# Two early transfers, a softplus and an attention mask moved between the engines of a four-layer transformer stack

### Which function is being tuned?

```python
f_logit = (kvf[..., 2 * FOX_WIDTH:] + b_f).astype(jnp.float32)
c_sh = jnp.cumsum(jax.nn.log_sigmoid(f_logit), axis=1).transpose(0, 2, 1)
x = x + 0.5 * swiglu(rmsnorm(x, ffn_norm[l, 0]), ffn_w_gate_up[l, 0], ffn_w_down[l, 0])
...
logits = logits + c_blk[..., :, None] - logf_cum[:, :, None, :]
logits = jnp.where(causal, logits, NEG_INF_2)
```

### What does the change do?

The two halves of `na_bias` go out on the SP queue, behind the weight chunks 3 and 4, and the constants behind the last chunk of `ev_o`; GpSimd sends neither and no longer waits for the fourth chunk. The exponential of the gates stands ahead of the gated layer, in place of a dummy Silu; the logarithm stays in its second pass (i = 1), and dummy Silus follow the exponential (in the first pass) and the logarithm. The subtraction from the causal mask is done by VectorE in four parts, one in each of the passes i = 2 to 5, which are taken out of its loop.

```diff
+                if isinstance(g, int) and g in (3, 4):
+                    half = NA_H * SLOTS * GRID // 2
+                    cols = slice((g - 3) * half, (g - 2) * half)
+                    sp.dma_start(region(R["na_bias"] + cols.start, half), a["na_bias"][:, cols]
+                                 ).then_inc(bias_in[g - 3], 16)
...
+                if st["name"] == "norm_mlp0":
+                    sp.dma_start(K[:, FIRST:], a["const"][:, FIRST:]).then_inc(consts_in, 16)
...
                             if s == 0 and sums_in(st, i):
-                                act.wait_ge(f_v, 1)
-                                A(f_abs, f_abs, ACT.Exp, scale=-1.0).then_inc(f_a, 1)
                                 act.wait_ge(f_a, 2)
                                 A(f_abs, f_abs, ACT.Ln, bias=1.0).then_inc(f_a, 1)
-                                A(ST[:, 60:61], G[:, 0:1], ACT.Silu)
+                            if st.get("sums") and isinstance(i, int) and i + s == 1:
+                                A(ST[:, 60 + i:61 + i], G[:, 0:1], ACT.Silu)
...
-                    A(ST[:, 60:61], G[:, 0:1], ACT.Silu)
+                    if st.get("sums"):
+                        act.wait_ge(f_v, 1)
+                        A(f_abs, f_abs, ACT.Exp, scale=-1.0).then_inc(f_a, 1)
+                    else:
+                        A(ST[:, 60:61], G[:, 0:1], ACT.Silu)
...
+            def fox_mask(part):
+
+                dve.wait_ge(ck_in, 32)
+                for t, hs in (((0, range(6)), (0, range(6, 8))), ((1, range(3)),), ((1, range(3, 6)),),
+                              ((1, range(6, 8)),))[part]:
+                    n_keys = P * (t + 1)
+                    dst = region(fox_bias_at[hs[0]], len(hs) * FBIAS).rearrange(
+                        "p (h n) -> p h n", n=FBIAS)[:, :, t * P:t * P + n_keys]
+                    ck = region(RB["ck"] + hs[0] * S, len(hs) * S).rearrange(
+                        "p (h n) -> p h n", n=S)[:, :, 0:n_keys]
+                    mask = const("causal")[:, t * S:t * S + n_keys].unsqueeze(1)
+                    last = V.tensor_tensor(dst, mask.to_broadcast([P, len(hs), n_keys]), ck, ALU.subtract)
+                last.then_inc(fox_masked, 1)
...
-                dve.wait_ge(bias_in, 16)
+                dve.wait_ge(bias_in[hs[0] // 4], 16)
...
                         if not (starts(i) and st["raised"]):
                             ahead(g0 + 2 * i + 1, slots[1])
+                        if st.get("sums") and isinstance(i, int) and 2 <= i < 6:
+                            fox_mask(i - 2)
                         dve.wait_ge(chunk_done, g0 + 2 * i + 2)
...
-                    after_first(dve, n // 2, body, 2 if st.get("sums") else 1)
+                    after_first(dve, n // 2, body, 6 if st.get("sums") else 1)
...
-            pool.wait_ge(raw_full[1], 32)
-            pool.dma_start(region(R["na_bias"], NA_H * SLOTS * GRID), a["na_bias"]).then_inc(bias_in, 16)
-            pool.dma_start(K[:, FIRST:], a["const"][:, FIRST:]).then_inc(consts_in, 16)
...
-                    pool.wait_ge(ck_in, 32)
-                    for t in range(TT):
-                        for hs in (range(6), range(6, 8)):
-                            n_keys = P * (t + 1)
-                            dst = region(fox_bias_at[hs[0]], len(hs) * FBIAS).rearrange(
-                                "p (h n) -> p h n", n=FBIAS)[:, :, t * P:t * P + n_keys]
-                            ck = region(RB["ck"] + hs[0] * S, len(hs) * S).rearrange(
-                                "p (h n) -> p h n", n=S)[:, :, 0:n_keys]
-                            mask = const("causal")[:, t * S:t * S + n_keys].unsqueeze(1)
-                            chain.inc(nc.gpsimd.tensor_tensor(
-                                dst, mask.to_broadcast([P, len(hs), n_keys]), ck, ALU.subtract))
-                    pool.wait_ge(pool_chain, chain.value())
+                    pool.wait_ge(fox_masked, 4)
```

More of the change, by code:

```diff
@@ L332, in build_program @@
         f_sum, f_turn, f_col = sem("f_sum"), sem("f_turn"), sem("f_col")
+        fox_masked = sem("fox_masked")
         ck_in = sem("ck_in")
@@ L343, in build_program @@
         conv_done = sem("conv_done")
-        bias_in = sem("bias_in")
+        bias_in = [sem(f"bias_in{i}") for i in range(2)]
         bias_ready = sem("bias_ready")
```

### What does the profiler show before the change?

The page is one execution under the profiler, slowest core; times in us unless marked ns, Lnnn a source line. Parts: engine busy times, 40 slices in busy tenths (PEclk is TensorE's granted clock), DMA queues, the critical chain, the costliest instruction groups (busy, mean ns, idle before and its releaser), DMA issues.

```text
span 1868.6 us, 27514 instructions
## 1 busy us (share of the span) xinstructions
PE 1816.1 (97%) x9739; PEld 1535.8 (82%) x9739; DVE 1209.5 (65%) x1523; ACT 936.1 (50%) x1395; POOL 297.0 (16%) x255
## 2 busy tenths in 40 slices
PE   8899999999999999999999989999999999999998
PEld 6678888888877888888888878888888888778886
DVE  5866745866865665576746756674667656656664
ACT  5455445334356544465545446554554445555543
POOL 1010021211201001110022930002006021020012
PEclk9999999999999999999999999999999999999999
DMA  6336555555421655555555535555555555345553
GB/s 224 124 104 189 181 183 177 180 180 192 169 91 62 195 182 193 189 180 190 191 186 181 185 125 180 191 190 188 180 174 197 185 187 174 112 147 180 191 190 135
DMA packets 215001, 320.30 MB, mean 171 GB/s; under 512 B 6024, under 2 KB 167056, under 8 KB 214672
## 3 DMA queue, kind: packets, MB, share of 16 engines
q1 hardware_dynamic: 213616, 313.45, 50.3%
q0 software_dynamic: 1024, 5.64, 0.8%
q10 hardware_dynamic: 288, 0.23, 0.0%
HBM read 318.24 MB, written 1.06 MB: 171 GB/s over the span
## 4 chain that ended last, share of the span: by engine, by line
PE 91%; DVE 4%; ACT 3%; issue 1%; DMA 1%; POOL 0%; DVEq 0%; SPq 0%; POOLq 0%; ACTq 0%
PE PS L662 25%; PE PS L667 14%; PE PS L669 14%; PE PS L668 14%; PE PS L660 13%; PE PS L656 4%; PE PS L657 2%; PE PS L774 2%; PE PS L809 1%; DVE W_lo L1287 1%; PE PS L792 1%; DMA W_raw<-in_ev_w_in 1%; PE PS L736 1%; ACT U L1107 1%; ACT U L1097 1%
## 5 line engine op out<-in xcount | busy, mean ns | idle before, releaser
L1287 DVE TENSOR_TENSOR W_lo<-W_raw,W_hi 128x1024 fp32r<-128x1024 f32 x598 | 772.6, 1331 | 284.3 <-ACT W_hi L1023 262.8
L662 PE MATMUL PS<-XN,W_hi 128*128 128x512 f32 x2072 | 738.5, 396 | 0.0
L1023 ACT ACTIVATE W_hi<-W_raw 128x1024 fp32r<-128x1024 f32 x598 | 598.6, 1050 | 175.7 <-PE PS L669 115.7
L660 PE MATMUL PS<-XN,W_lo 128*128 128x256 f32 x2072 | 578.4, 279 | 0.0
L662 PEld LDWEIGHTS PS<-XN,W_hi 128*128 128x128 f32 x2072 | 388.8, 188 | 79.9
L660 PEld LDWEIGHTS PS<-XN,W_lo 128*128 128x128 f32 x2072 | 390.6, 189 | 13.6
L1820 POOL TENSOR_TENSOR SX<-U,SX 128x512 fp32r<-128x512 f32 (+1 forms) x98 | 128.7, 1317 | 1132.3 <-ACT SX L1090 1132.3
L667 PE MATMUL PS<-W_hi,SX 128*128 128x512 f32 x780 | 303.8, 390 | 1.7 <-DVE W_lo L1287 1.7
L669 PE MATMUL PS<-W_hi,SX 128*128 128x512 f32 x780 | 303.0, 389 | 0.0
L668 PE MATMUL PS<-W_lo,SX 128*128 128x512 f32 x780 | 303.0, 388 | 0.0
L1036 ACT ACTIVATE T<-PS 128x512 f32<-128x512 f32 x152 | 91.0, 598 | 404.5 <-PE PS L662 404.4
(11 more groups left out here) (168 smaller groups left out, 1528.8 us busy)
## 6 DMA issues: line engine op xcount, KB each, us to landing
W_raw<-in_ffn_w_gate_up SPq DMA_DIRECT2D x88, 1024.0 KB, 5.0
W_raw<-in_mlp_w SPq DMA_DIRECT2D x64, 1024.0 KB, 5.1
W_raw<-in_ffn_w_down SPq DMA_DIRECT2D x44, 1024.0 KB, 4.8
W_raw<-in_od_w_in SPq DMA_DIRECT2D x36, 1024.0 KB, 5.1
W_raw<-in_a_w_in SPq DMA_DIRECT2D x14, 1024.0 KB, 4.9
W_raw<-in_mem_w_kv SPq DMA_DIRECT2D x8, 1024.0 KB, 4.9
W_raw<-in_w_kvf SPq DMA_DIRECT2D x8, 1024.0 KB, 5.3
W_raw<-in_ev_w_in SPq DMA_DIRECT2D x6, 1024.0 KB, 5.5
```

The source lines that it names most:

```text
L660: mm(bank[:, S:], wT(W_lo, slot, k, fb), xn[:, k, 0, :], start=False, stop=False)
L662: last = mm(bank, wT(W_hi, slot, k, fb), both, start=False, stop=k == KD - 1)
L1023: A(W_hi[:, slot, halves(h)], W_raw[:, slot, halves(h)], ACT.Copy).then_inc(w_hi, 1)
L1287: V.tensor_tensor(W_lo[:, slot, halves(h)], W_raw[:, slot, halves(h)], W_hi[:, slot, halves(h)], ALU.subtract).then_inc(w_lo, 1)
```

### How long did it take before?

| | us |
|---|---|
| median of 3 runs | 1873.07 (1871.04 to 1873.87) |
| the profiled execution, time | 1870.41 |
| its span, first to last instruction | 1868.6 |
| TensorE matmuls busy | 1816.1 (97%) |
| VectorE busy | 1209.5 (65%) |
| ScalarE busy | 936.1 (50%) |
| GpSimd busy | 297.0 (16%) |
| share of the chain that ended last | PE 91%, DVE 4%, ACT 3%, issue 1%, DMA 1% |

### What did the forecast say?

The prediction took TensorE to bound the kernel, standing still some 52 us in all. Its terms summed as 3.3 - 0.5 - 0.3 + 2.9 = 5.4 us gained, so 1867.7 us, range 1864.5 to 1871.5.

### Did it help?

The kernel needs nearly the same time, 0.46% less.

The kernel after took 1863.24 us in the median of 4 runs (1861.81 to 1864.84), beside 1872.05 us for the kernel before on the same chip; the ratio is 0.9954 with a 95% interval of 0.9942 to 0.9966. Timed again it took 1862.46 us, ratio 0.9950 (0.9936 to 0.9963). It is clearly faster, by more than was forecast: 1867.7 us stood in the prediction, with 1864.5 us as the lower end of its range.

A forecast was written before the change was run, and what follows sets the result against it.

The forecast's parts named there:

- The start: Around 25 us: TensorE's idle 1.84 us for the roots and 1.5 us before the following chunk close, together 3.3 us.
- The deduction: Taken off the start's gain: 0.5 us for bias halves between weight chunks and 0.3 us for the constants.
- The forecast way to end slower: Bias halves and constants hold back weight chunks, eating the start's gain and adding about 7 us: 1877 us; slower 0.04.
- The scan's wait: Around 1400 us: one table load leaves, the scan comes some 1.6 us earlier, TensorE's 1.0 us wait goes.
- The masks: GpSimd's mask subtraction overlaps a VectorE instruction (3.78 instead of 0.69 us); the late split costs TensorE 1.9 us.
- The rival: Masks-only run: the 1 MB spread delays weight chunk and split; TensorE's wait near 1416 us stays 1 us or more.

### Why the time fell by more than predicted

**The cause.** The kernel got faster because TensorE, which is busy for 97% of the span, no longer stands still in three places: at the start, for the scan of the forget gates, and behind the mask subtraction. Compared matmul by matmul in the traces of before and after (how much earlier the same matmul starts), these gained 4.10, 1.11 and 2.24 us, 7.45 us together. The largest is at the start. GpSimd's program had a wait for the fourth weight chunk and two transfer instructions ahead of the first norm's roots. The chain of waits of the kernel before runs through all of them, though the roots needed none (start, duration, what):

```profile
16.41 5.15 DMA W_raw<-in_ev_w_in
...
21.85 0.79 POOL U L1771
22.64 0.55 POOL K L1772
...
23.65 0.57 POOL ST L1763
...
24.70 0.57 POOL ST L1763
```

With the transfers moved to the SP queue and nothing else changed, the kernel took 1866.39 us beside 1872.08 us. With the transfers left on GpSimd's own queue but put behind the roots, it took 1866.89 us, and both gained the same 4.10 us at the same matmuls. So the queue that carries the transfers, and their place between weight chunks, have no visible part in the gain: the order in GpSimd's program has it. No run separates the wait from the two transfer instructions. By the rows the wait ended at 21.56 us, the two instructions took 1.34 us, and the roots were done at 25.27 us; TensorE could have used them at about 23.33 us (its last matmul before them started at 23.09 us, and they follow each other at 0.24 us). As an estimate from these rows, the instructions were some 1.3 us of the 1.9 us by which the roots were late, and the wait the rest.

**The start was predicted for the right reason and sized too low.** The prediction said that TensorE's wait for the roots and the wait before the chunk behind it would both close, which they did. It summed them to 3.3 us from two listed idle times of 1.84 and 1.5 us; the trace gave 4.1 us over the stretch. This is the first of the two terms that failed. The idle times that a profile lists run from the modelled end of the last matmul, but in the steady flow the next one starts before that end. In the kernel before:

```profile
23.09 0.39 PE L662 MATMUL PS<-XN,W_hi 128*128 128x512 f32 x1
...
28.46 0.40 PE L662 MATMUL PS<-XN,W_hi 128*128 128x512 f32 x1
30.35 0.47 PE L656 MATMUL PS<-XN,W_hi 128*128 128x512 f32 x1 [1.49 <-issue]
```

From 28.46 to 30.35 us is 1.89 us from start to start. After the change the same pair is 0.23 us apart (26.57 and 26.80 us): 1.66 us gained where the row lists 1.49. The pair around the roots went from 2.23 us to 0.24 us, 1.99 us gained where the row lists 1.84. That makes 3.65 us. Another 0.2 us is in the first matmuls behind the two gaps, which follow each other more slowly, and 0.2 us lies at 20 to 21 us, ahead of them.

**The deduction was wrong, and is the second term that failed.** The prediction took off 0.5 us for the bias halves between weight chunks and 0.3 us for the constants. Neither shows. In the kernel after ScalarE waits 0.64 us for the weight chunk behind the bias halves, where it waited 1.87 us before, and the constants go out at 114.3 us, 7.7 us ahead of the next weight chunk:

```profile
28.24 2.01 ACT L1031 ACTIVATE W_hi<-W_raw 128x1024 fp32r<-128x1024 f32 x2 [0.64 <-DMA W_raw<-in_ev_w_in]
```

```profile
114.29 0.35 SPq L572 DMA_DIRECT2D K<-in_const  x1
122.03 48.00 SPq L560 DMA_DIRECT2D W_raw<-in_mlp_w  x9
```

With only the transfers moved to the SP queue, TensorE's matmuls start 4.08 us ahead of those of the kernel before at 35 us and still 4.07 us ahead at 575 us, behind both transfers, so nothing of the start's gain is given back. This step was argued without a row, and costs the forecast as much as the undersized gaps do. The forecast way to end slower, chunks that miss their turn behind these transfers, did not happen either.

**The scan's wait was right in the trace.** With the exponential moved ahead of the layer, TensorE's wait for VectorE's scan of the gates was to go. It was forecast at 1.0 us and gave 1.11 us: one of three table loads of 1.28 us left the second pass, ScalarE handed the chunk's result over earlier, and TensorE no longer waits for the scan. This term comes from the exponential alone, as the kernel with just this part and the whole change without it both show in their traces. In time it isn't proven. The whole change without it took 1863.76 us beside 1862.46 us, but with only the exponential moved the kernel took 1872.98 us beside 1872.08 us, and where its 1.11 us went is open.

**The masks were right.** The prediction blamed GpSimd's subtraction of the sums from the causal mask for a late split of a weight chunk. It held up a VectorE product for 3.1 us (3.78 us instead of 0.69 us), which made the next split late and stopped TensorE for a listed 1.9 us. With only the masks moved the kernel took 1868.14 us beside 1872.08 us, no such product took over 0.69 us, and the matmuls behind that stretch started 2.24 us earlier. The rival, that the 1 MB spread of the sums delayed the weights, is ruled out: that kernel still has the transfer and a wait of 0.6 us of ScalarE for the weight chunk behind it, and TensorE loses nothing. VectorE's own mask operations, forecast at 3.7 us, took 1.29, 0.95, 0.95 and 0.68 us, 3.9 us in all, each in a pass with 1.9 us to spare.

The Trainium skill, page "SBUF — State Buffer", section on who interferes with whom, has a rule that fits the place: a VectorE instruction with both inputs in SBUF contends with a GpSimd instruction that reads SBUF, and whichever comes second waits until the first is done. The trace agrees for that product (two SBUF inputs): it started at 1411.04 us while a GpSimd subtraction of 3.50 us, the longest of four, was under way, and took 3.78 us against 0.69 us elsewhere. The four subtractions of the kernel before:

```profile
L1851 POOL TENSOR_TENSOR U<-K,U x4: 743/2152/3504, 1407.5 to 1414.2; 128x768 f32<-128x768 f32 x1, 128x256 f32<-128x256 f32 x1, 128x1536 f32<-128x1536 f32 x1, 128x512 f32<-128x512 f32 x1
```

**The sum.** Forecast 5.4 us; the three places hold 7.45 us, the miss being 1.6 us at the start (0.8 us of deductions, 0.8 us of size) and 0.45 us in the other two. Timed were 8.8 us (6.4 to 10.9 by the interval) and, again, 9.5 us (6.9 to 12.0). Some 1.0 us of the forecast's absolute time is its base: it counted from the median of three runs, 1873.07 us, where 27 further runs of the same kernel gave 1872.08 us. The remaining 1.4 to 2 us between the trace and the timed medians is not fully explained. An estimated 1.0 us of it goes with the granted clock, whose mean is 0.9950 in 5 executions of the whole change and 0.9936 in the 9 of the kernel before beside them (some 0.7 us for each 0.001 within one kernel); and the intervals reach down to 7.45 us. That the time fell below the whole range is thus part wrong terms, part a base that was too high, and part this remainder, which nobody had forecast.

### What carries over to other kernels?

Read an in-order engine's program for waits and transfers that stand ahead of a short instruction on the critical path; putting the short one first was worth as much as moving the transfers away. When a gap closes, count it from start to start of the neighbouring matmuls, since the listed idle time leaves out their overlap (0.15 to 0.17 us for each of the pairs measured here). Don't take off for a feared contention without a row that shows it, and take as base many runs where the effect is a third of a per cent.

### What did the runs show of the hardware that was not expected?

The two profiled executions of the kernel after differ by 2.1 us in when TensorE's last matmul starts, and by far the largest step is where the granted clock differs. The window of 105 to 115 us, at the end of an attention stage and in the first weight matmuls behind it, has a mean clock of 0.66 in the first execution (half speed in part of it, that is 1.2 GHz of 2.4), and 1.00 in the second:

```profile
105.00:115.00 10.00, 9.06 (x38) 6.37 (x39) 3.34 (x5) 4.13 (x7) 2.50 (x2) 0.66 0.05 3
```

```profile
105.00:115.00 10.00, 9.17 (x50) 6.97 (x51) 3.18 (x5) 4.04 (x7) 2.50 (x2) 1.00 0.20 54
```

TensorE did 38 matmuls in one and 50 in the other, and from 100 to 120 us the first falls 2.68 us behind the second. The kernel before has such a stretch at 580 to 590 us, near the end of another attention stage, with a clock of 0.83, which the kernel after lacks; there the kernel after gains 1.2 us:

```profile
580.00:590.00 10.00, 8.23 (x58) 6.17 (x54) 4.68 (x10) 6.67 (x14) 2.76 (x2) 0.83 0.01 2
```

Among the other profiled executions, the one of the kernel with only the masks moved has this low stretch too, and the other five run there at full clock, among them that of the kernel with only the exponential moved, which changes nothing before it. Whether the change makes it rarer, and gains its 1.2 us on average, is open.

In each of these attention stages TensorE works on small matmuls with waits between them (up to 3.8 us at 80 to 116 us and up to 1.0 us at 560 to 590 us in the kernel before). One such stretch costs as much as the scan's wait that the change removed, which is why one profile's span is no measure of a part worth 1 us.

ScalarE's table load took 1283 ns wherever it stood, in the kernels before and after. The Trainium skill, page "ScalarE: Activation LUTs", section on what a table load costs, has the same 1283 ns, and a drain of about 1380 ns besides for a switch of sets. The trace agrees on the load; the drain isn't seen here: in the kernel before a load starts at 1396.92 us, 1.73 us after the one before it, with the logarithm of 0.42 us between:

```profile
1395.19 1.28 ACT L1194 ACT_TABLE_LOAD   x1
1396.48 0.42 ACT L1194 ACTIVATE U<-U 8x256 f32<-8x256 f32 x1
1396.92 1.28 ACT L1195 ACT_TABLE_LOAD   x1
```
